# Hybrid SSD/HGRN2 encoder block: the SSD's weighted x on VectorE from PSUM, both directions' exponents in one bank, score weights on ScalarE

## What was changed

VectorE multiplies the turned x chunks by their weights straight from PSUM, in pieces between the taps of the next group's convolutions; the last group's are done in the steps themselves. A bank is opened again only when VectorE has read it too. ScalarE copies only x of the first chunk (x0) and B (bt). The exponents of both directions, each of which is zero outside its triangle, are added in one PSUM bank and go through one exponential; ScalarE weights the masked scores in eight operations per group, VectorE adds the two directions' and multiplies once. ssd2 takes three banks in place of four.

```diff
+        chunk_use = {}
+        for g in range(GROUPS):
+            chunk_use[USE["ssd1", g]] = xd_ok, g + 1
+            chunk_use.update({USE["ssd1", g] + c: (xw_ok, 6 * g + (0, 1, 2, 4)[c]) for c in range(1, 4)})
+            chunk_use[USE["ssd2", g]] = xw_ok, 6 * g + 6
...
             def aux_open(u):
                 if u >= 4:
                     pe.wait_ge(aux_free[u % 4], u // 4)
+                if u - 4 in chunk_use:
+                    pe.wait_ge(*chunk_use[u - 4])
                 return aux(u)
...
                     for c, (v, k) in enumerate(CHUNKS[:4]):
-                        turn_chunk(aux_open(u + c), co, v, k)
+                        turn_chunk(aux_open(u + c), co, v, k, 3 if c else 2)
...
+                    a = aux_open(u + 2)
                     for d in range(2):
                         pe.wait_ge(rseg_ok, 2 * (2 * arg + d + 1))
-                        a = aux_open(u + 2 + d)
-
                         hi, lo = rseg_parts[d]
-                        pe.matmul(a[:, :], strict_r[:, d, :], hi, start=True, stop=False)
-                        pe.matmul(a[:, :], strict_r[:, d, :], lo, start=False, stop=True).then_inc(aux_done, 1)
+                        pe.matmul(a[:, :], strict_r[:, d, :], hi, start=(d == 0), stop=False)
+                        mm = pe.matmul(a[:, :], strict_r[:, d, :], lo, start=False, stop=(d == 1))
+                    mm.then_inc(aux_done, 1)
...
                     a = aux_open(u)
                     pe.wait_ge(xw_ok, 6 * (arg + 1))
+                    for c in range(1, 4):
+                        pe.wait_ge(*aux_read(USE["ssd1", arg] + c))
+                    pe.wait_ge(*aux_read(USE["ssd2", arg]))
...
-                    for c in range(4):
+                    a = aux_in(u)
+                    act.activation(ssd["x0"][:, :], a[:, 0:2 * P], ACT.Copy).then_inc(aux_free[u % 4], 1)
+                    for c in range(1, 4):
                         a = aux_in(u + c)
-                        act.activation(ssd["xbt"][:, c, :], a[:, 0:3 * P], ACT.Copy).then_inc(aux_free[(u + c) % 4], 1)
+                        act.activation(ssd["bt"][:, c - 1, :], a[:, 2 * P:3 * P], ACT.Copy).then_inc(aux_free[(u + c) % 4], 1)
                 elif name == "ssd2":
                     a = aux_in(u)
-                    act.activation(ssd["xbt"][0:XT, 4, :], a[0:XT, 0:3 * P], ACT.Copy).then_inc(aux_free[u % 4], 1)
+                    act.activation(ssd["bt"][0:XT, 3, :], a[0:XT, 2 * P:3 * P], ACT.Copy).then_inc(aux_free[u % 4], 1)
+                    a = aux_in(u + 2)
+                    act.activation(ssd["e"][:, :, :], a[:, :].rearrange("p (h t) -> p h t", t=P), ACT.Exp).then_inc(aux_free[(u + 2) % 4], 1)
+
+                    act.wait_ge(*aux_read(u + 1))
                     for d in range(2):
-                        a = aux_in(u + 2 + d)
-                        act.activation(ssd["e"][d][:, :, :], a[:, :].rearrange("p (h t) -> p h t", t=P), ACT.Exp).then_inc(aux_free[(u + 2 + d) % 4], 1)
+                        for h in range(HPG):
+                            c = HEADS * d + HPG * arg + h
+                            ins = act.activation(ssd["cbd"][:, d, h, :], ssd["cbm"][:, d, :], ACT.Copy, scale=m["dt"][:, 0, c:c + 1])
+                    ins.then_inc(cbd_ok, 1)
                 elif name == "ssd3":
...
+            def weighted(g, w, c, n, dst=None):
+
+                k = CHUNKS[c][1]
+                u = USE["ssd1", g] + c if c < 4 else USE["ssd2", g]
+                a = aux_in(u)
+                dve.wait_ge(*aux_read(u))
+                if c == 0:
+                    dve.tensor_tensor(heads(ssd["xd"][:, :], HPG, PD), heads(a[:, 0:2 * P], HPG, PD), wide(row[:, RD + HPG * g:RD + HPG * (g + 1)], HPG, PD), mul).then_inc(xd_ok, 1)
+                else:
+                    scale = m["wd"][0:k, w, HPG * g:HPG * (g + 1)].unsqueeze(2).broadcast_to([k, HPG, PD])
+                    dve.tensor_tensor(heads(ssd["xw"][n][0:k, :], HPG, PD), heads(a[0:k, 0:2 * P], HPG, PD), scale, mul).then_inc(xw_ok, 1)
+
+            def chunks_read(g, part):
+
+                if part == 0:
+                    dve.wait_ge(wd_ok, 6)
+                    weighted(g, None, 0, None)
+                    weighted(g, 0, 1, 2)
+                elif part == 1:
+                    weighted(g, 1, 2, 3)
+                elif part == 2:
+                    weighted(g, 4, 3, 0)
+                    weighted(g, 2, 3, 4)
+                else:
+                    weighted(g, 5, 4, 1)
+                    weighted(g, 3, 4, 5)
+
+            def scores_read(g):
+                u = USE["ssd2", g] + 1
+                a = aux_in(u)
+                dve.tensor_tensor(ssd["cbm"][:, :, :], a[:, 0:P].unsqueeze(1).broadcast_to([P, 2, P]), incl2, mul).then_inc(aux_free[u % 4], 1)
+
+            def scores_weighted(g, part):
+
+                cbd, e = ssd["cbd"], ssd["e"]
+                if part == 0:
+                    dve.wait_ge(cbd_ok, g + 1)
+                    own.add(dve.tensor_tensor(cbd[:, 0], cbd[:, 0], cbd[:, 1], add))
+                else:
+                    own.wait()
+                    dve.wait_ge(*aux_read(USE["ssd2", g] + 2))
+                    dve.tensor_tensor(e[:, :, :], e[:, :, :], cbd[:, 0], mul).then_inc(wy_ok, 1)
...
+                    if g and q == 0 and k < TAPS - 1:
+                        chunks_read(g - 1, k - 1)
+                    if g and q == 1 and k == 2:
+                        chunks_read(g - 1, 3)
+                    if g and q == 1 and k == 3:
+                        scores_read(g - 1)
+                    if g and q == 2 and k in (2, 3):
+                        scores_weighted(g - 1, k - 2)
...
+                elif name == "ssd1":
+                    if arg == GROUPS - 1:
+                        for part in range(3):
+                            chunks_read(arg, part)
                 elif name == "ssd2":
-
-                    a = aux_in(u + 1)
-                    g, cbd = arg, ssd["cbd"]
-                    dve.tensor_tensor(ssd["cbm"][:, :, :], a[:, 0:P].unsqueeze(1).broadcast_to([P, 2, P]), incl2, mul).then_inc(aux_free[(u + 1) % 4], 1)
-                    dve.wait_ge(*aux_read(u + 1))
-                    for d in range(2):
-                        c = HEADS * d + HPG * g
-                        own.add(dve.tensor_tensor(cbd[:, d], ssd["cbm"][:, d, :].unsqueeze(1).broadcast_to([P, HPG, P]), wide(m["dt"][:, 0, c:c + HPG], HPG, P), mul))
-
-                    e = [v[:, :, :] for v in ssd["e"]]
-                    own.wait()
-                    for d in range(2):
-                        dve.wait_ge(*aux_read(u + 2 + d))
-                        own.add(dve.tensor_tensor(e[d], e[d], ssd["cbd"][:, d], mul))
-                    own.wait()
-                    dve.tensor_tensor(e[0], e[0], e[1], add).then_inc(wy_ok, 1)
+                    if arg == GROUPS - 1:
+                        chunks_read(arg, 3)
+                        scores_read(arg)
+                elif name == "ssd3":
+                    if arg == GROUPS - 1:
+                        scores_weighted(arg, 0)
+                        scores_weighted(arg, 1)
...
-                elif name == "ssd2":
-                    g, xbt = arg, ssd["xbt"]
-                    pool.wait_ge(wd_ok, 6)
-                    if g:
-                        pool.wait_ge(y_ok, g)
-                    for c in range(4):
-                        pool.wait_ge(*aux_read(USE["ssd1", g] + c))
-                    pool.wait_ge(*aux_read(u))
-                    for n, (w, c) in enumerate(((4, 3), (5, 4), (0, 1), (1, 2), (2, 3), (3, 4))):
-                        k = CHUNKS[c][1]
-                        pool.tensor_tensor(heads(ssd["xw"][n][0:k, :]), heads(xbt[0:k, c, 0:2 * P]), per_head(m["wd"][0:k, w, HPG * g:HPG * (g + 1)], k), mul).then_inc(xw_ok, 1)
-                    x = heads(xbt[:, 0, 0:2 * P])
-                    pool.tensor_tensor(heads(ssd["xd"][:, :]), x, per_head(row[:, RD + HPG * g:RD + HPG * (g + 1)]), mul).then_inc(xd_ok, 1)
```

More of the change, by code:

```diff
@@ L237 @@
 TILE = {(kind, arg): t for t, (kind, arg, _, _) in enumerate(TILES)}
-STEP_BANKS = {"norm1": 2, "norm2": 3, "q_turn": 2, "turn_h": 2, "dt_turn": 1, "dt_sums": 1, "ssd1": 4, "ssd2": 4, "ssd3": 1, "ssd4": 2,
+STEP_BANKS = {"norm1": 2, "norm2": 3, "q_turn": 2, "turn_h": 2, "dt_turn": 1, "dt_sums": 1, "ssd1": 4, "ssd2": 3, "ssd3": 1, "ssd4": 2,
               "hg1": 3, "hg2": 2, "hg3": 1, "y_turn": 2, "o_turn": 1, "m_turn": 1, "x_turn": 1, "a_turn": 1}
@@ L390, in late_mem @@
                      co=[[new(f"co{s}{q}", [P, T if q < 3 else OWN]) for q in range(4)] for s in range(2)],
-                     xbt=new("xbt", [P, 5, 3 * P]), xw=[new(f"xw{n}", [P, 2 * P]) for n in range(6)],
+                     x0=new("x0", [P, 2 * P]), bt=new("bt", [P, 4, P]), xw=[new(f"xw{n}", [P, 2 * P]) for n in range(6)],
                      xd=new("xd", [P, 2 * P]),
                      rseg=[new(f"rseg{d}", [P, HPG, P], F32R) for d in range(2)],
```

(20 more changed lines are left out.)

## What the kernel has to compute

```python
def ssd_chunked(x, dt, A, Bm, Cm):
    acs = jnp.cumsum((dt * A).reshape(b, c, Q, G, Hg), axis=2)
    xdt = (x * dt[..., None]).reshape(b, c, Q, G, Hg, P)
    seg = acs[:, :, :, None] - acs[:, :, None, :]
    Lm = jnp.exp(jnp.where(mask, seg, -jnp.inf))
    CB = jnp.einsum('bctgn,bcsgn->bctsg', Cc, Bc)
    y_diag = jnp.einsum('bctsg,bctsgh,bcsghp->bctghp', CB, Lm, xdt)
    decay_to_end = jnp.exp(acs[:, :, -1:] - acs)
    states = jnp.einsum('bcsgn,bcsgh,bcsghp->bcghpn', Bc, decay_to_end, xdt)
    ...
    y_off = jnp.einsum('bctgn,bcghpn,bctgh->bctghp', Cc, prev, jnp.exp(acs))
    return (y_diag + y_off).reshape(b, T, H, P)
...
y = (y_fwd + y_bwd)[:, npad:] + d_skip.astype(f32)[:, None] * xs
```

## Where the time went without the edit

| | |
|---|---|
| Time, median of 2 runs | 958.43 us (957.99 to 958.86) |
| The profiled execution: its own time | 958.47 us |
| Its span on the slowest core (core 5) | 956.6 us |
| Busy over the span: TensorE, VectorE, ScalarE, GpSimd | 92%, 75%, 51%, 53% |
| VectorE busy in 500-520, 520-540, 540-560, 560-580, 580-600 us | 18.61, 19.43, 18.52, 19.43, 19.15 us |
| TensorE busy in the same slices | 19.52, 16.03, 18.05, 16.56, 17.32 us |
| In 600-620 us: TensorE, GpSimd busy | 14.63, 20.00 us |
| GpSimd: 24 xw, 4 xd in all | 23.9, 2.4 us |
| VectorE, convolution steps of 532 columns: 2 at 547.93 us, 3 at 570.06 us | 1.57, 3.20 us |

### Profiler output for the unedited kernel

The page is one execution under the profiler, slowest core; times in us unless marked ns, Lnnn a source line. Parts: engine busy times, 40 slices in busy tenths (PEclk is TensorE's granted clock), DMA queues, the critical chain, the costliest instruction groups (busy, mean ns, idle before and its releaser), DMA issues. The chain is left out here.

```text
span 956.6 us, 15381 instructions; the slowest of 8 cores (948.6 to 956.6 us)
## 1 busy us (share of the span) xinstructions
PE 882.1 (92%) x5953; PEld 804.5 (84%) x5953; DVE 713.9 (75%) x971; ACT 483.3 (51%) x684; POOL 508.1 (53%) x355
## 2 busy tenths in 40 slices
PE   5898898989999899997989798799999999889997
PEld 5898898989899899996879585589999998667774
DVE  5778667666678675459989999836655567989997
ACT  6434343334334243454633444745656557677775
POOL 0962232321342324424657474946565656879996
PEclk9999999999999999999979899979999999999999
DMA  8412323222232325433614233644322234999993
GB/s 249 146 59 59 108 81 101 88 84 69 100 103 56 111 67 185 137 111 112 200 64 135 69 129 112 197 141 124 88 67 69 87 88 133 300 327 320 334 323 133
DMA packets 37655, 130.64 MB, mean 137 GB/s; under 512 B 4176, under 2 KB 4432, under 8 KB 37456
## 3 DMA queue, kind: packets, MB, share of 16 engines
q1 hardware_dynamic: 37584, 129.66, 43.8%
HBM read 129.12 MB, written 0.52 MB: 136 GB/s over the span
## 5 line engine op out<-in xcount | busy, mean ns | idle before, releaser
L1715 POOL TENSOR_TENSOR wlo<-raw,whi 128x320 fp32r<-128x320 f32 (+4 forms) x227 | 381.5, 1696 | 401.1 <-ACT whi L904 400.9
L904 ACT ACTIVATE whi<-raw 128x1024 fp32r<-128x1024 f32 (+3 forms) x264 | 242.8, 938 | 165.6 <-PE slot L640 97.1
L590 PE MATMUL slot<-x_parts,whi 128*128 128x266 f32 (+2 forms) x1376 | 235.9, 291 | 12.6 <-DVE x_parts L1231 10.2
L590 PEld LDWEIGHTS slot<-x_parts,whi 128*128 128x128 f32 (+1 forms) x1376 | 196.9, 190 | 15.9 <-DVE wlo L1199 11.3
L1199 DVE TENSOR_TENSOR wlo<-raw,whi 128x704 fp32r<-128x704 f32 (+2 forms) x162 | 195.9, 1249 | 17.3 <-ACT whi L904 16.5
L590 PE MATMUL slot<-x_parts,wlo 128*128 128x266 f32 (+2 forms) x688 | 147.5, 288 | 0.0
L590 PEld LDWEIGHTS slot<-x_parts,wlo 128*128 128x128 f32 (+1 forms) x688 | 110.3, 189 | 0.2
L640 PE MATMUL slot<-x_parts,whi 128*128 128x266 f32 x408 | 81.3, 297 | 0.0
L1350 DVE SCALAR_TENSOR_TENSOR ca<-ci,vec,ca 128x532 f32<-128x532 f32 (+1 forms) x64 | 70.5, 1102 | 1.7
L640 PEld LDWEIGHTS slot<-x_parts,whi 128*128 128x128 f32 x408 | 68.3, 202 | 0.0
L659 PE MATMUL slot<-whi,x_parts 128*128 128x512 f32 x160 | 50.2, 416 | 16.4 <-DVE wlo L1199 10.3
(11 more groups left out here) (313 smaller groups left out, 1850.3 us busy)
## 6 DMA issues: line engine op xcount, KB each, us to landing
raw<-w_all SPq DMA_DIRECT2D x198, 512.0 KB, 5.0
raw<-w_core SPq DMA_DIRECT2D x16, 512.0 KB, 5.0
raw<-w_all SPq DMA_DIRECT2D x16, 384.0 KB, 3.7
raw<-w_all SPq DMA_DIRECT2D x16, 320.0 KB, 3.2
h<-x_in SPq DMA_DIRECT2D x8, 266.0 KB, 8.5
row<-rvec SPq DMA_DIRECT2D x1, 2088.0 KB, 10.1
mat<-cmat SPq DMA_DIRECT2D x1, 576.0 KB, 6.5
y_own<-y SPq DMA_DIRECT2D x2, 256.0 KB, 2.5
```

Of the source, the lines that this page charges most:

```text
L590: mm = pe.matmul(s[0:m, BANK * bank:BANK * bank + c], w[b % RING][:, m * i:m * (i + 1)], x(i, u, u + c), start=(i == 0 and n == 0), stop=( ...
L904: ins = act.activation(whi[b % RING][:, c], src, ACT.Copy)
L1715: ins = pool.tensor_tensor(wlo[b % RING][:, v], src[:, v.start - c.start:], whi[b % RING][:, v].bitcast(F32), ALU.subtract)
```

## Timing with the edit

The edit saved 0.63% of the run time.

The changed kernel takes 953.1 us (median of 9 runs, 951.07 to 953.67) against 958.39 us (8 runs) for the kernel before: a ratio of 0.9937, 95% interval 0.9926 to 0.9947, so 5.3 us less. The span of the slowest core fell from 956.6 to 951.0 us, and the median of the eight spans from 953.8 to 947.1 us.

A forecast was written before the change was run, and what follows sets the result against it. VectorE, busy 18 to 19.4 us of every 20 between about 480 and 630 us, was taken to nearly set the pace. Gains of 6 (xw wait), 4 (last group) and 2 us (contention) sum to 12, hence 946 us, range 934 to 957.

The forecast's parts named there:

- The step that failed: ScalarE: eight small operations more per group, but shorter evictions and one exponent fewer; it is only half busy.
- the 10.0 us that TensorE stood for GpSimd's weighted x (xw): TensorE's three stands for xw between about 480 and 630 us: 6 of 10.0 us gained, saturated VectorE keeping part.
- In the last group the weighted x out of GpSimd's way: Last group, where xw is made while GpSimd works on: about 4 us gained.
- Less contention with GpSimd on the convolutions: VectorE's 532-wide convolution steps, 1.07 us beside xw and 0.78 without: about 2 us gained.
- VectorE's own changed work: VectorE, per group: about 3.2 us less and 2.9 us more for seven products from PSUM, so about level.
- The products from PSUM at 0.42 us: VectorE takes on seven products from PSUM per group, priced by the nearest row at 0.42 us: 2.9 us more.
- The sum that stays, at 0.77 us: VectorE keeps one sum per group, counted within its about 3.2 us less.
- The strongest way to the other side: ScalarE waits for cbm in order, TensorE for banks VectorE reads late: four groups lose 4 us each, about 963 us.
- One reading of the profile before: Between about 480 and 630 us: VectorE busy 18 to 19.4 us of every 20, TensorE losing 2 to 5.

## Review

### Why the prediction was wrong

The prediction was 946 us by a gain of 12 us; 5.3 us came (958.4 to 953.1 us). Its range of 934 to 957 us held the time, and its sign was right, but the sum was more than twice too large.

The step that failed is the one on ScalarE: it was taken to have room for eight small operations per group, the score weights, since it was "only half busy", and they were put at nothing. The main cause of the measured outcome is that these operations stand in ScalarE's ordered stream, behind a wait for VectorE's masked scores and ahead of the next weight split (whi) that VectorE itself needs next. In the two steady groups VectorE's work fell by 5.3 us (79.3 to 73.9 us busy), its waits for whi rose by 5.9 us (1.3 to 7.2 us), and the groups took 83.4 us in place of 82.8. With the score weights alone put back on VectorE its waits for whi fell to 0.3 us, the same two groups took 78.3 us and the kernel 940.8 us: the move to ScalarE cost 11 to 12 us of the 17.6 us that the rest of the change brings. With the weights still on ScalarE but behind the next split the groups took 79.6 us, so most of the loss there lies in the place in the order and not in the work.

Point by point:

- Of the 10.0 us that TensorE stood for GpSimd's weighted x (xw), 6 us were counted. That wait of TensorE did go. In the steady groups nothing came of it: TensorE's waits there went from 12.5 to 13.6 us, now for VectorE's late wlo (7.5 us) and for banks that VectorE had not read (3.9 us). The first group's stretch did gain, 2.1 us. The term was sound without the step that failed: with the score weights back on VectorE the first and the steady groups took 9.1 us less than before the change, against the 8 us counted for this wait and the contention.
- In the last group the weighted x out of GpSimd's way was to bring about 4 us. It came to 5.6 us, and the size was in good part luck: TensorE's stand for GpSimd fell from 4.02 to 1.46 us on core 5, but this brought the end of the stand only 1.4 us nearer. The other 4.8 us on that core came behind it, where the granted clock was 0.54 before (near the 1.2 GHz level) and 1.00 after (2.4 GHz), of which the prediction says nothing. A core of the kernel before that kept 1.00 took 29.6 us for the stretch, another 34.3 us at 0.61, after stands of 1.70 and 1.78 us. With the last group's weighted x alone put back on GpSimd the whole gain was gone (ratio to before 1.0046), on six cores with the slow products and on two of these with a stand of 10.3 us that the kernel before did not have; the core with the full clock and no further stand took 27.7 us, no more than after the change (28.4).
- Less contention with GpSimd on the convolutions was put at about 2 us. It was worth more: in two steady groups the 24 convolution steps of 532 columns took 23.3 us in place of 26.9, and the 11 splits 13.4 in place of 16.1. VectorE's busy time fell by 5.3 us in all. It could not be cashed in, for it turned into the wait for whi.
- VectorE's own changed work was priced about level; in the same two groups it rose from 9.0 to 10.9 us. The products from PSUM at 0.42 us were right (0.40 to 0.43 us, all 24 xw). The sum that stays, at 0.77 us, was mis-sized: it took 1.2 to 2.7 us, 2.0 on average, as it now falls beside GpSimd's splits.
- The strongest way to the other side, as the prediction gave it, was ScalarE's wait for VectorE's masked scores in its ordered stream, with 4 us lost in each of four groups and 963 us. Four times 4 us on top of 958.4 would be 974 us; 963 comes out only with the gain of 12 us taken off as well. The mechanism is the one that acted in the steady groups. Its size was about 2.5 us a group in the steady groups (83.4 less 78.3, halved), so it ate the gain there and did not turn the sign.
- One reading of the profile before was too wide: VectorE's 18 to 19.4 us of every 20 hold from 480 to 600 us, but from 600 to 620 us it was busy 17.6 us and from 620 to 630 us not at all; and between 500 and 520 us TensorE lost 0.5 us and not 2 to 5.

The Trainium skill, "Perfetto Trace Analysis", section "Optimizing Scalar/DVE Operations", says that moving work to ScalarE may make sense if VectorE is saturated. The traces here show when it does not: VectorE was rid of 1.4 us of work per group (what the two wide products took once they were back on it) and got a wait of 3.5 us in return.

Not settled: what each of the other two parts (x from PSUM, one exponent) is worth by itself was not tried, and what kept TensorE's clock up in the last group is not shown.

### What to carry to other kernels

An engine that is half busy over the span is not free at a given point: before giving it work, look at what stands next in its order and who waits for that. Work that waits for engine A must not stand ahead of what A needs next, or A's saved time comes back as a wait. And price a VectorE operation by what GpSimd does at that moment: the same wide product cost 1.25 us beside GpSimd and 0.70 us almost without. Before a shorter stretch is put down to a shorter wait, compare cores that held the same granted clock there: on core 5 the clock gave 4.8 us of the last group's gain and the shorter wait 1.4.

### What the runs showed of the hardware

VectorE's operations with both operands in SBUF stretched beside GpSimd and the products with one operand in PSUM did not. The xw products took 0.40 to 0.43 us in every case, on all cores, one of them (521.94 us, core 5) in the midst of a GpSimd operation of 1.50 us. The sum of the two score weights, both operands in SBUF, took 1.2 to 2.7 us beside GpSimd's splits, and the convolution steps of 532 columns 1.36 to 1.43 us in place of 0.76. The Trainium skill, "SBUF — State Buffer", section "Who interferes with whom", says that a VectorE instruction with two SBUF inputs contends with a GpSimd instruction that reads SBUF, by an exclusive lock, and one with at most one SBUF input does not, outside the modes in which VectorE uses both of its ports. The traces agree for these operations. The first convolution step, which reads one tensor from SBUF, took 1.34 us beside GpSimd too, and 0.50 us without (518.76 and 527.95 us, core 5); in which mode it ran no run shows.

The far end of this was not expected. In the run with the last group's xw on GpSimd one VectorE split stood still on core 0 for nearly the whole of four GpSimd splits in a row, 615.54 to 623.30 us; VectorE's timeline there:

```profile
615.17 8.88 DVE L1226 TENSOR_TENSOR wlo<-raw,whi 128x704 fp32r<-128x704 f32 x1 [4.84 <-ACT whi L923]
623.98 0.68 DVE L1391 TENSOR_TENSOR cbd<-cbd 128x512 f32<-128x512 f32 x1
```

Without GpSimd beside it such a split took 0.88 us. TensorE stood 10.3 us for it; a part of this is VectorE's own wait of 4.84 us for whi ahead of the split. Core 3 of the same execution shows the same (8.95 us). Why GpSimd kept its turn through all four was not tried.

TensorE's granted clock did not follow from the length of its last stand. After stands of 1.70 and 1.78 us (kernel before, cores 1 and 6) it was 1.00 and 0.61 up to the last y; after two stands of 2.90 us (last group's xw on GpSimd, cores 7 and 4) it was again 1.00 and 0.61.
